# Four column tiles for the compression products of a sparse attention

## What was changed

The stationary operand is padded to 32 columns (the position's column stands twice). The 32 products of a layer become eight steps of four: keys and values, each in two halves of the contraction, go to four column tiles of 32, which write to partitions 0 to 31, 32 to 63, 64 to 95 and 96 to 127 of one bank. One eviction of 128 x 128 takes the place of two of 31 x 128. `with_pos` becomes 128 x 60: one product now adds the two halves, adds the position's row and transposes. It is made once, by a clearing, a reduction and two additions, instead of by one addition.

```diff
-        with_pos = sb("with_pos", [2 * NCMP + 1, 2 * NCMP])
+        with_pos = sb("with_pos", [P, 2, 2 * NCMP])
...
-                for v in range(2):
-                    bank = lin_bank()
-                    pe.wait_ge(blk_ready, layer + 1)
-                    pe.wait_ge(sel_ok, 1)
-                    w = plain(CMP_STRIDE, CMP_HID)
-                    for l in range(CMP_STRIDE):
-                        mm = pe.matmul(PS[0:2 * NCMP + 1, bank, 0:CMP_HID], kblk[:, v, l, :], w[:, l, :],
-                                       start=(l == 0), stop=(l == CMP_STRIDE - 1))
-                    mm.then_inc(lin_full, 1)
+                bank = lin_bank()
+                lin_bank()
+                pe.wait_ge(blk_ready, layer + 1)
+                pe.wait_ge(sel_ok, 1)
+                w = [plain(CMP_STRIDE, CMP_HID) for _ in range(2)]
+                steps = CMP_STRIDE // 2
+                for step in range(steps):
+                    for tile in range(4):
+                        v, l = tile // 2, tile % 2 * steps + step
+                        mm = pe.matmul(PS[CMP_COLS * tile:CMP_COLS * (tile + 1), bank, 0:CMP_HID], kblk[:, v, l, :],
+                                       w[v][:, l, :], start=(step == 0), stop=(step == steps - 1))
+                mm.then_inc(lin_full, 2)
                 rows()
                 turn(t_nsa)
                 kc_bank = lin_bank()
                 pe.wait_ge(lin_out, c.lin - 1)
-                for v in range(2):
-                    mm = pe.matmul(PS[:, kc_bank, 256 + 30 * v:286 + 30 * v], t_hid[v], with_pos[:], start=True, stop=True)
-                mm.then_inc(turned, 1)
+                pe.matmul(PS[:, kc_bank, 256:316], hid_rows_sb, with_pos[:].rearrange("p v n -> p (v n)"), start=True,
+                          stop=True).then_inc(turned, 1)
...
-                for v in range(2):
-                    take(hid_rows_sb[:, v, :], rows=2 * NCMP + 1)
+                c.lin += 2
+                act.wait_ge(lin_full, c.lin)
+                act.activation(hid_rows_sb, PS[:, 4 + (c.lin - 2) % 4, 0:CMP_HID], ACT.Copy).then_inc(lin_out, 2)
...
+                    folded = norm_tmp[:, 0:CMP_COLS]
+                    dve.memset(with_pos[:], 0.0)
+                    seq(dve.tensor_reduce(folded, ident[:].rearrange("p (j n) -> p n j", n=CMP_COLS), AX, ALU.add))
+                    for v in range(2):
+                        half = slice(64 * v, 64 * v + 64)
+                        ins = dve.tensor_tensor(with_pos[half, v, :], folded[half, 0:2 * NCMP],
+                                                folded[half, 2 * NCMP:2 * NCMP + 1].to_broadcast([64, 2 * NCMP]), ALU.add)
+                    ins.then_inc(sel_ok, 1)
```

More of the change, by code:

```diff
@@ L47 @@
 CMP_LEN, CMP_STRIDE, CMP_HID = 32, 16, 128
+CMP_COLS = 32
 NCMP = (S - CMP_LEN) // CMP_STRIDE + 1
@@ L192, in tap_matrix @@
             return taps_h[:, j, :] if j < T * KC else taps_s[:, j - T * KC + 4, :]
-        hid_rows_sb = otmp[0:2 * NCMP + 1, :].rearrange("p (v h) -> p v h", v=2)
+        hid_rows_sb = otmp[:, 0:CMP_HID]
         QT = scr[:, 0:24 * S].rearrange("p (m s) -> p m s", s=S)
@@ L198, in build @@
         SQ = scr[:, 4096:4096 + CC * S].rearrange("p (c s) -> p c s", c=CC)
-        kblk = PT[:].rearrange("p a b c d -> p (a b c d)")[:, 0:CMP_LEN * 31].rearrange(
+        kblk = PT[:].rearrange("p a b c d -> p (a b c d)")[:, 0:CMP_LEN * CMP_COLS].rearrange(
             "p (v l n) -> p v l n", v=2, l=CMP_LEN // 2)
@@ L488, in build @@
         ln_mean, ln_var = PS[:, 6, 0:S], PS[:, 6, 0:T]
-        t_hid = [hid_rows_sb[:, v, :] for v in range(2)]
         t_kc = ([kc_sb[0:NCMP, 0:2, :].rearrange("p g d -> p (g d)")], kcT[:, 0:NCMP].unsqueeze(1), None)
@@ L1648, in block_rows @@
                 for r in range(2):
-                    ins = act.activation(kblk[64 * r:64 * r + HD, :, :, 2 * NCMP], cpos[:, layer, :, r::2], ACT.Copy)
+                    ins = act.activation(kblk[64 * r:64 * r + HD, :, :, 2 * NCMP:],
+                                         cpos[:, layer, :, r::2].unsqueeze(3).to_broadcast([HD, 2, CMP_STRIDE, 2]), ACT.Copy)
                 ins.then_inc(blk_ready, 1)
@@ L2606, in _ @@
                     lambdas()
-                    dve.tensor_tensor(with_pos[:], ident[0:2 * NCMP + 1, 0:2 * NCMP],
-                                      ident[0:2 * NCMP + 1, 2 * NCMP:2 * NCMP + 1].to_broadcast([2 * NCMP + 1, 2 * NCMP]),
-                                      ALU.add).then_inc(sel_ok, 1)
+                    folded = norm_tmp[:, 0:CMP_COLS]
[6 more added lines that the diff above has]
+                    ins.then_inc(sel_ok, 1)
                 turn_base = c.turn
```

## The computation

```python
def compress_blocks(kv, pos_emb, w1, w2):
    b, s = kv.shape[0], kv.shape[1]
    n_cmp = n_cmp_blocks(s)                       # 15
    idx = np.arange(n_cmp)[:, None] * CMP_STRIDE + np.arange(CMP_LEN)[None, :]
    blocks = kv[:, idx] + pos_emb[None, None, :, None, :]
    blocks = blocks.transpose(0, 1, 3, 2, 4).reshape(b, n_cmp, N_KV_HEADS, CMP_LEN * HEAD_DIM)
    hid = jax.nn.gelu(jnp.einsum('bnkf,fh->bnkh', blocks, w1))
    return jnp.einsum('bnkh,hd->bnkd', hid, w2)
```

## Where the time went without the edit

| What | Value |
|---|---|
| Time, median of 3 runs | 2445.47 us (2443.97 to 2446.52) |
| Profiled execution, span | 2446.9 us |
| TensorE (PE) busy | 2402.0 us, 98% |
| VectorE (DVE) busy | 1770.3 us, 72% |
| ScalarE (ACT) busy | 1465.1 us, 60% |
| Compression products, both layers | 128 records, first start 78.9 us, last start 481.4 us |
| Position products, a layer | 4 records, 0.62 us |
| Eviction of a bank to `otmp` | 0.27 us, 2 a layer |
| Addition that makes `with_pos`, once, at 46.00 us | 0.17 us |
| PE's wait for the input X, once | 6.0 us |

### Profiler output for the unedited kernel

How to read it: one execution, slowest core, us unless ns; L and a number is a source line. 1 busy time by engine, 2 the same in 40 slices (tenths; PEclk the granted TensorE clock), 3 DMA queues, 4 the chain that set the end, 5 groups by cost and what they waited for, 6 DMA issues and landing times.

```text
span 2446.9 us, 31480 instructions
## 1 busy us (share of the span) xinstructions
PE 2402.0 (98%) x11747; PEld 1996.6 (82%) x11747; DVE 1770.3 (72%) x2224; ACT 1465.1 (60%) x1816; POOL 104.0 (4%) x115
## 2 busy tenths in 40 slices
PE   8999999999999999999999999999999999999998
PEld 7888888887888888888888888888878888887886
DVE  6865445777898989888888888857555565755554
ACT  6644444556777777777777777665544445554443
POOL 1400000400100000000000000000000000000000
PEclk9989999989999999999999999999999999999999
DMA  8225554405999999999999999724525542453551
GB/s 290 90 69 207 189 189 153 163 15 200 357 350 370 348 371 346 369 349 369 348 370 348 374 346 366 257 82 172 190 99 195 188 148 95 155 187 107 190 189 43
DMA packets 244487, 565.30 MB, mean 231 GB/s; under 512 B 8928, under 2 KB 15520, under 8 KB 244384
## 3 DMA queue, kind: packets, MB, share of 16 engines
q1 hardware_dynamic: 244384, 563.90, 65.2%
HBM read 562.82 MB, written 1.05 MB: 230 GB/s over the span
## 4 chain that ended last, share of the span: by engine, by line
PE 84%; issue 8%; DVE 5%; ACT 2%; DMA 0%; POOL 0%; DVEq 0%; SPq 0%; POOLq 0%; ACTq 0%
PE PS L863 24%; PE PS L865 24%; PE PS L864 24%; PE PS L1051 2%; PE PS L1016 2%; PE PS L1028 1%; ACT SM L1666 1%; PE PS L1277 1%; PE PS L935 1%; DVE HTl L2056 1%; DVE Wl L2049 1%; DVE scr L2194 1%; PE PS L1238 1%; PE PS L960 1%; PE PS L924 1%
## 5 line engine op out<-in xcount | busy, mean ns | idle before, releaser
L2455 DVE TENSOR_TENSOR Wl<-ring,Wh 128x2048 fp32r<-128x2048 f32 x334 | 762.0, 2299 | 100.9 <-ACT Wh L1791 100.9
L1791 ACT ACTIVATE Wh<-ring 128x2048 fp32r<-128x2048 f32 x334 | 639.9, 1919 | 127.7 <-PE PS L865 127.7
L2049 DVE TENSOR_TENSOR Wl<-ring,Wh 128x2048 fp32r<-128x2048 f32 (+3 forms) x194 | 435.3, 2251 | 284.8 <-ACT Wh L1573 284.6
L1573 ACT ACTIVATE Wh<-ring 128x2048 fp32r<-128x2048 f32 (+3 forms) x194 | 365.0, 1890 | 224.2 <-PE PS L865 223.3
L863 PE MATMUL PS<-Wh,HTh 128*128 128x512 f32 (+3 forms) x1184 | 465.2, 393 | 5.1 <-DVE Wl L2049 4.7
L865 PE MATMUL PS<-Wh,HTl 128*128 128x512 f32 (+3 forms) x1184 | 457.2, 386 | 0.0
L864 PE MATMUL PS<-Wl,HTh 128*128 128x512 f32 (+3 forms) x1184 | 456.6, 386 | 0.0
L863 PE MATMUL PS<-Wh,xgh 128*128 128x512 f32 x896 | 354.2, 395 | 1.8 <-DVE Wl L2455 1.2
L865 PE MATMUL PS<-Wh,xgl 128*128 128x512 f32 x896 | 349.5, 390 | 0.0
L864 PE MATMUL PS<-Wl,xgh 128*128 128x512 f32 x896 | 348.9, 389 | 0.0
L863 PEld LDWEIGHTS PS<-Wh,HTh 128*128 128x128 f32 x1184 | 223.5, 189 | 50.0 <-DVE Wl L2049 5.0
(11 more groups left out here) (330 smaller groups left out, 2618.1 us busy)
## 6 DMA issues: line engine op xcount, KB each, us to landing
ring<-in_moe_w_gate SPq DMA_DIRECT2D x112, 1024.0 KB, 7.1
ring<-in_moe_w_up SPq DMA_DIRECT2D x112, 1024.0 KB, 7.2
ring<-in_moe_w_down SPq DMA_DIRECT2D x112, 1024.0 KB, 6.9
ring<-in_mlp_w SPq DMA_DIRECT2D x64, 1024.0 KB, 5.2
ring<-in_w_in SPq DMA_DIRECT2D x28, 1024.0 KB, 5.3
ring<-in_w_out SPq DMA_DIRECT2D x16, 1024.0 KB, 6.0
ring<-in_cross_wkv SPq DMA_DIRECT2D x16, 1024.0 KB, 12.4
ring<-in_ffn_w_gate SPq DMA_DIRECT2D x14, 1024.0 KB, 5.0
```

What stands on the lines that cost most here:

```text
L1573: act.activation(Wh[:, i % SPLITS, 0:n], ring[:, r % RING, 0:n], ACT.Copy).then_inc(w_hi, 1)
L1791: act.activation(Wh[:, (base + i) % SPLITS, :], ring[:, (raw + i) % RING, :], ACT.Copy).then_inc(e_hi, 1)
L2049: dve.tensor_tensor(Wl[:, i % SPLITS, 0:n], ring[:, r % RING, 0:n], Wh[:, i % SPLITS, 0:n].bitcast(F32), ALU.subtract).then_inc(w_lo, 1)
L2455: dve.tensor_tensor(Wl[:, (base + i) % SPLITS, :], ring[:, (raw + i) % RING, :], Wh[:, (base + i) % SPLITS, :].bitcast(F32), ALU.subtract) ...
```

## Forecast, written ahead of the run

VectorE's last rotated rows were taken to bound the stage. A gain of 0.3 to 1.2 us against 0 to 0.5 us for added VectorE work gave about 2,445.0 us, range 2,441.5 to 2,449.0.

## Timing with the edit

Change in run time: +0.20%.

The changed kernel took 2448.45 us in the median of 12 runs (2445.49 to 2458.0), against 2444.93 us for the kernel before in 12 runs (2443.41 to 2446.78). The medians differ by 3.52 us, 0.14%; the ratio of the runs is 1.0020, 95% interval 1.0013 to 1.0028: slower by a small amount that is clear of noise. The runs of the changed kernel spread over 12.5 us, those of the kernel before over 3.4 us.

A forecast was written before the change was run, and what follows sets the result against it.

The forecast's parts named there:

- a gain of only 0.3 to 1.2 us: Whole kernel: faster compression products save 0.3 to 1.2 us, since TensorE then waits for VectorE's last rotated rows.
- the limits of the gain: Transposes behind the compression: TensorE can come forward by at most 0.35 us in the first layer, 1.15 in the second.
- The estimate of 1.8 us for tiles side by side: Compression products: with four column tiles running side by side, a quarter of 7.17 us, about 1.8 us a layer, stays.
- The dearer making of `with_pos`: VectorE at about 46 us, once: a clearing, a reduction and one more addition cost 0.5 us, partly absorbed by later waits.
- a term for the wait for VectorE's rows: Before the transposes: rows end at 85.62 and 480.50 us; the rest of roughly 5.4 us freed per layer becomes idle.
- its strongest rival: Attention start: nearly 5 us idle drops the clock to 1.2 GHz, about 2,448.5 us; within 0.12 for slower by over 0.2%.
- the 1.7 us: Attention start: 1.7 us lost per clock drop, from a mean clock of 0.83 after the 6.0 us input wait.
- The variant in which a fall lasted through the first attention units: First attention units: a clock drop lasting through them gives some 2,455 us; no separate chance given.

## Afterwards

### Why the prediction missed: the idle time was taken as free

The prediction put a gain of only 0.3 to 1.2 us on the faster products, because TensorE would then wait for VectorE's rows, and gave 2445.0 us with a chance of 0.12 for slower by over 0.2%. The kernel became slower by 3.5 us in the median, with a ratio of 1.0020.

**The main cause.** The four column tiles cut the products from 7.17 to 1.95 us a layer and left TensorE idle for 4.54 and 3.72 us in the slowest run, which was profiled. Toward the end of that idle time its clock fell from 2.4 to 1.2 GHz, and the transposes, scores and convolution taps at the start of the attention ran at half speed: the transposes took 2.82 us instead of 1.53. The stretch from the start of the products to the first transposes of probabilities grew from 15.09 to 18.89 and 18.07 us. On one chip the changed kernel took 2448.80 us in the median, with 48.5 us at 1.2 GHz in the mean of its runs; with the same gaps filled by matmuls that nobody reads it took 2446.83 us with 33.8 us, and the kernel before 2447.06 us with 35.2 us. The filled kernel keeps the tiles, the setup on VectorE, the single eviction and the early refill of the weight ring, and its interval there (0.9990 to 1.0008) leaves these at most 2.0 us together; on that chip the extra time at 1.2 GHz was gone once the gaps were filled. In the traces the clock fell at all seven gaps that were left open and at none of the nine compressions without one. Two of the seven are in the kernel before with three quarters of the products left out, and no tiles.

**Right: the limits of the gain.** The prediction said that VectorE's rows bound the stage, so that at most 0.35 and 1.15 us could be gained. With the gaps filled, 0.24 and 1.08 us were gained up to the first transposes of probabilities. Of that nothing is left to measure at the end: the filled kernel's ratio is 0.9999 (0.9990 to 1.0008) on one chip and 1.0006 (0.9997 to 1.0015) on another. The estimate of 1.8 us for tiles side by side was met by 1.95 us. The Trainium skill, "TensorEngine Tiling (Array Packing)", section "Theoretical Speedup", gives up to 4 times for a dimension of at most 32; here it was 3.7 times (7.17 / 1.95).

**Nearly right: the setup.** The dearer making of `with_pos` was estimated at 0.5 us of VectorE time, partly absorbed. Counted from the instruction ahead of it, the next split of weights came 0.74 us later, and the one after that was not late.

**Wrong: the clock is missing from the sum.** The step that failed is that the sum takes the idle time behind the faster products as free: it has a term for the wait for VectorE's rows and none for the clock behind that wait, and no reason is given. The prediction did name the fall of the clock, as its strongest rival, at 1.7 us per fall and about 2,448.5 us for two, and left it within a chance of 0.12. The runs showed a fall behind every open gap that was traced. In the changed kernel, with both gaps or only the second open, a fall cost 0.9 to 3.8 us up to the first transposes of probabilities, against the kernel before. So the 1.7 us was of the right size. That the median, 2448.45 us, met the rival's sum so closely is luck: the cost of one fall varied by a factor of four.

The row that the 1.7 us came from was also read too coarsely. It is a mean clock of 0.83 between 10 and 20 us, which the prediction put down to TensorE's 6.0 us wait for the input. The kernel before in finer windows:

```profile
10.00:12.00 2.00, 1.25 (x6) 0.68 (x4) 0.82 (x1) 2.00 (x5) 0.00 (x0) 1.00 1.06 388
12.00:14.00 2.00, 0.47 (x1) 0.47 (x2) 2.00 (x4) 2.00 (x3) 0.00 (x0) 0.84 1.05 385
14.00:16.00 2.00, 2.00 (x6) 1.52 (x6) 2.00 (x3) 2.00 (x9) 0.00 (x0) 0.50 1.06 390
16.00:18.00 2.00, 2.00 (x9) 1.58 (x8) 2.00 (x7) 1.84 (x2) 0.00 (x0) 0.81 1.03 383
```

The clock was still 1.00 after the 6.0 us wait, through 10 to 12 us, and fell before 14 us, toward the end of a second wait of 2.27 us. So a fall had already come with a wait shorter than the new gaps, which spoke for a larger chance. There the clock was back before 18 us. Behind the compression it was down for 13.7 us in both layers of the slowest run, and for 3.4 and 6.8 us in another run of the same kernel, whose gaps were no shorter (4.88 and 4.06 us). What decides how long it stays down is not shown. The variant in which a fall lasted through the first attention units, about 2,455 us, is the slowest run traced, at 2458.0 us; two more runs lay near 2457 us and were not traced.

**The clock explains the spread as well.** With the runs of a kernel on all chips taken together, a straight line through them gives 0.31 to 0.41 us of time for each microsecond at 1.2 GHz, and extended to no time at 1.2 GHz all these lines lie between 2432 and 2434.5 us. As far as such lines can tell, the kernels differ by no more than 2.5 us apart from the time at half clock. The traces give the same price: against the filled kernel on one chip, the five falls traced with the tiles in place cost 0.30 to 0.39 us per microsecond at 1.2 GHz. The kernel before also loses the clock, at the end of the attention (0.50 between 135 and 148 us); its runs spread over 3 to 6 us.

The Trainium skill, "TensorE: Matmul & The Clock Gate", section "HAM oscillation — how this bites in real kernels", describes bursts of matmuls that end in a wait, and a next burst that starts at half clock. The trace of the changed kernel's slowest run agrees: 0.50 between 86 and 92 us behind the wait. By that rule the idle time should have been priced as lost clock, as the measured 3.8 and 3.0 us of that run are.

**What stays open.** In the slowest run some of the 9.4 us over the profile of before came later, at the end of the attention of both layers, with 41 us at half clock instead of 31. Whether that follows from the first fall is not shown: in the other traces this time is 17 to 24 us, with gaps open or filled. On one chip the filled kernel had single runs of up to 2453 us, and 39 us at 1.2 GHz in the mean against 34 for the kernel before; none of its slow runs was traced. The cost of one gap by itself was not resolved by the medians.

### What to carry to other kernels

Before shortening TensorE work that stands ahead of a wait for another engine, find when that engine is done: the freed time becomes idle time, and the granted clock behind idle time is part of the price. Read the clock in windows as short as the gap and at the gap itself, and in more than one execution: here half clock lasted 3.4 to 13.7 us behind gaps of much the same length. If the spread between runs grows with a change, compare the mean granted clock of each run before looking for another cause.

### What the hardware showed that was not expected

- Four column tiles in f32, given their products in turn, ran 3.7 times as fast as one after another in the full array, and the same 64 records sorted by tile still took only 5.95 us instead of 7.17.
- A fall behind the same gap of 4.5 to 4.9 us lasted from about 85 to 98 us in one run and ended before 92 us in another. These runs of the same kernel took 2458.0 and 2446.24 us; part of that difference is half clock later in the attention, 41 us against 17.
- Each microsecond at half clock cost 0.31 to 0.41 us of the whole, less than the half that a program bound by TensorE alone would lose.
